# Casting 41 expert weight pieces to bfloat16 in memory ahead of their loads, building the last expert's one-hot tiles early, and spreading the last norm over three engines

## The diff under test

- 41 of the 384 expert pieces (16 in layer 0, 25 in layer 1; from expert 1 on, per expert `w2` quarters 1 and 3 and `w3` quarter 2) are first copied from memory to memory with a cast to bfloat16, into `moe_half`; their later loads into `wslot` read that copy and cast nothing. The copies are issued on GpSimd's queue in the attention and recurrence stages, before and between the weight loads of the stages, most of them with at most two under way; a wait for all of them stands ahead of the first gather of each layer.
- The one-hot tiles of the last expert are built into `sel` while expert 14 runs, for all 16 tiles, and the tail reads them there, in both layers.
- In the last norm of layer 1, VectorE centres and multiplies by the gain, ScalarE then scales by the reciprocal deviation, and GpSimd adds the bias; before, VectorE did the scale and bias in a second pass. The statistics have six places instead of three.

```diff
--- before.py
+++ after.py
@@ -108,6 +108,17 @@
 
     def __init__(self, src, shape, slot, nth):
         self.src, self.shape, self.slot, self.nth = src, shape, slot, nth
+        self.home = None
+
+
+NHALF = (16, 25)
+
+
+def halved(l):
+
+    tags = [(e_, nm, fg) for e_ in range(1, NE) for nm, fg in (('w2', 1), ('w2', 3))]
+    tags += [(e_, 'w3', 2) for e_ in range(1, NE)]
+    return sorted(tags[:NHALF[l]])
 
 
 def build_program():
@@ -139,6 +150,7 @@
     moe_w2 = din("moe_w2", [2, NE, 4, 128, 4096])
     mrow_d = nc.dram_tensor("mod_rows", [len(MODROWS), D], F32).ap()
     xm_d = nc.dram_tensor("xm_rows", [T, D], BF16).ap()
+    half_d = nc.dram_tensor("moe_half", [sum(NHALF), 128, 4096], BF16).ap()
     y_d = nc.dram_tensor("y", [T, D], F32, kind="ExternalOutput").ap()
     kv_d = nc.dram_tensor("kv_out", [T, 512], F32, kind="ExternalOutput").ap()
     st_d = nc.dram_tensor("st_out", [8, 1024], F32, kind="ExternalOutput").ap()
@@ -222,6 +234,9 @@
                         shape = [P, 4, D] if nm == 'w2' else [P, KC, 512]
                         src = W[l, e_, fg].rearrange("p (a b) -> p a b", b=shape[2])
                         pieces[f'{nm}_{l}_{e_}_{fg}'] = Piece(src, shape, s, held[s])
+                        if (e_, nm, fg) in halved(l):
+                            k = sum(NHALF[:l]) + halved(l).index((e_, nm, fg))
+                            pieces[f'{nm}_{l}_{e_}_{fg}'].home = half_d[k]
                         held[s] += 1
                         j += 1
 
@@ -272,11 +287,34 @@
                 p = pieces[tag]
                 if p.nth > 0:
                     e.wait_ge(w_used[p.slot], p.nth)
-                e.dma_start(out=wslot(p), in_=p.src).then_inc(w_full[p.slot], 16)
+                if p.home is None:
+                    e.dma_start(out=wslot(p), in_=p.src).then_inc(w_full[p.slot], 16)
+                else:
+                    e.dma_start(out=wslot(p), in_=p.home.rearrange("p (a b) -> p a b", b=p.shape[2])).then_inc(w_full[p.slot], 16)
                 issued[0] += 1
                 if tag == last:
                     return
 
+
+        half_st = [sem(f'half_st{i}') for i in range(2)]
+        nhalf = [0]
+
+        def halve(e, n, paced):
+
+            for _ in range(n):
+                k = nhalf[0]
+                l = 0 if k < NHALF[0] else 1
+                e_, nm, fg = halved(l)[k - sum(NHALF[:l])]
+                W = {'w1': moe_w1, 'w3': moe_w3, 'w2': moe_w2}[nm]
+                if paced and k >= 2:
+                    e.wait_ge(half_st[k % 2], 16 * (k // 2))
+                e.dma_start(out=half_d[k], in_=W[l, e_, fg]).then_inc(half_st[k % 2], 16)
+                nhalf[0] += 1
+
+        def halves_there(e):
+
+            for i in range(2):
+                e.wait_ge(half_st[i], 16 * ((nhalf[0] + 1 - i) // 2))
 
         sa, sv, sg = sem('act_step'), sem('dve_step'), sem('pool_step')
         stage_end = sem('stage_end')
@@ -584,7 +622,7 @@
         gT = m_r.alloc('gT', [P, 2, NE], F32)
         idxT = m_r.alloc('idxT', [P, 2, NE], F32)
         idxI = m_r.alloc('idxI', [P, 2, NE], U32)
-        fst = m_r.alloc('ffn_st', [P, 3, 8], F32)
+        fst = m_r.alloc('ffn_st', [P, 6, 8], F32)
         selT = [m_r.alloc(f'selT{i}', [P, GRP * 2, 128], BF16) for i in range(2)]
         yg1 = m_r.alloc('yg1', [P, GRP, 2, D], BF16)
         l1_r = over(m_r)
@@ -607,16 +645,18 @@
         fewb = rt_r.alloc('fewb', [P, 4], BF16)
         yg = [ex_r.alloc('yg0', [P, GRP, 2, D], BF16), yg1]
         sel = ex_r.alloc('sel', [P, NT, 256], BF16)
+        selL = sel.rearrange("p t (k c) -> p t k c", k=2)
         xgT = [ex_r.alloc(f'xgT{i}', [P, 8, 256], BF16) for i in range(2)]
         hid = [ex_r.alloc(f'hid{i}', [P, 4, 256], BF16) for i in range(2)]
         s1 = [ex_r.alloc(f'silu{i}', [P, 256], F32) for i in range(2)]
 
         per = {'tr': NT, 'xt': NT, 'lg': NT, 'sub': 1, 'exp': 1, 'affn': 2, 'atr': 2, 'cnt': 45, 'tot': 15, 'tie': 2, 'toff': 1, 'tkn': 1,
-               'soff': 1, 'slot': 1, 'str': 1, 'split': 6, 'gi': NE, 'gie': 3 * NE, 'selb': NT * NE, 'gat': 2 * NE, 'gev': 2 * NE,
-               'hmm': 16 * NE, 'silu': 16 * NE, 'hid': 16 * NE, 'stb': NT * NGRP, 'smm': 2 * NT * NGRP,
+               'soff': 1, 'slot': 1, 'str': 1, 'split': 6, 'gi': NE, 'gie': 3 * NE, 'selb': NT * NE, 'stl': NT, 'gat': 2 * NE, 'gev': 2 * NE,
+               'hmm': 16 * NE, 'silu': 16 * NE, 'hid': 16 * NE, 'stb': NT * (NGRP - 1), 'smm': 2 * NT * NGRP,
                'sadd': 2 * NT * NGRP, 'ymm': 3 * NE, 'yev': 4 * NE}
         msem = {k: sem(f'moe_{k}') for k in per}
         xm_st, xg_ld = sem('xm_st'), [sem(f'xg_ld{i}') for i in range(2)]
+        tl_sc = sem('tl_sc')
         tl_mean, tl_sq, tl_std, tl_nrm, tl_z = (sem(f'tl_{k}') for k in ('mean', 'sq', 'std', 'nrm', 'z'))
 
         def moe_at(l):
@@ -865,13 +905,18 @@
             def scatter(g, tc):
                 i = g * NT + tc
                 mem = members(g)
-                e.wait_ge(*q('stb', i + 1))
+                if g < NGRP - 1:
+                    e.wait_ge(*q('stb', i + 1))
+                    st = selT[tc % 2]
+                else:
+                    e.wait_ge(*q('stl', tc + 1))
+                    st = selL[:, tc]
                 for dh in range(2):
                     e.wait_ge(*free[6 + dh])
                     if tc == 0:
                         e.wait_ge(*q('yev', 4 * (mem[-1] + 1)))
                     for k in range(2 * len(mem)):
-                        mm = e.matmul(ps[6 + dh], selT[tc % 2][:, k, :], yg[mem[0] // 2 % 2][:, mem[k // 2] % 2, k % 2, dh * 512:(dh + 1) * 512],
+                        mm = e.matmul(ps[6 + dh], st[:, k, :], yg[mem[0] // 2 % 2][:, mem[k // 2] % 2, k % 2, dh * 512:(dh + 1) * 512],
                                       start=k == 0, stop=k == 2 * len(mem) - 1)
                     mm.then_inc(msem['smm'], 1)
                     free[6 + dh] = q('sadd', 2 * i + dh + 1)
@@ -1145,15 +1190,20 @@
 
             def spread(tc):
                 n = NT * l + tc
-                s = fst[:, tc % 3, :]
+                s = fst[:, tc % 6, :]
                 e.wait_ge(tl_mean, n + 1)
                 e.activation(out=tsq, in_=xres[:, tc, :], func=AF.Square, bias=s[:, 2:3], scale=1.0 / 32, accum_out=s[:, 3:4]).then_inc(tl_sq, 1)
                 e.wait_ge(tl_sq, n + 1)
                 e.activation(out=s[:, 6:7], in_=s[:, 3:4], func=AF.Sqrt, bias=LN_EPS, scale=1.0).then_inc(tl_std, 1)
 
             if l == 1:
-                for tc in range(NT):
-                    spread(tc)
+                for t in range(NT + 2):
+                    if t < NT:
+                        spread(t)
+                    if t >= 2:
+                        tc = t - 2
+                        e.wait_ge(tl_nrm, NT + tc + 1)
+                        e.activation(out=xres[:, tc, :], in_=xres[:, tc, :], func=AF.Copy, scale=fst[:, tc % 6, 4:5]).then_inc(tl_sc, 1)
                 return
             e.wait_ge(cols_ok, 2)
             for kind, n in TAIL0:
@@ -1437,6 +1487,12 @@
                                           scalar2=idxT[:, k % 2, mem[k // 2]:mem[k // 2] + 1], op0=ALU.add, op1=ALU.is_equal)
                 ins.then_inc(msem['stb'], 1)
 
+            def selL_build(tc):
+                for k in range(2):
+                    ins = e.tensor_scalar(out=selL[:, tc, k, :], in0=iota128, scalar1=float(128 * tc), scalar2=idxT[:, k, NE - 1:NE],
+                                          op0=ALU.add, op1=ALU.is_equal)
+                ins.then_inc(msem['stl'], 1)
+
             def scatter_add(g, tc, s=None):
                 i = g * NT + tc
                 for dh in range(2):
@@ -1496,6 +1552,11 @@
                         sel_build(e_ + 2)
                     if e_ + 2 < NE and fg == 1:
                         slot_values(e_ + 2)
+                    if e_ == NE - 2:
+                        if fg == 0:
+                            e.wait_ge(*q('gie', 3 * NE))
+                        for tc in range(4 * fg, 4 * fg + 4):
+                            selL_build(tc)
                 e.wait_ge(*q('ymm', 3 * (e_ + 1)))
                 for jc in range(2):
                     for dh in range(2):
@@ -1505,19 +1566,19 @@
                                                scalar=gT[:, jc, e_:e_ + 1], in1=g5[:, dh * 512:(dh + 1) * 512], op0=ALU.mult,
                                                op1=ALU.mult).then_inc(msem['yev'], 1)
             e.wait_ge(row_ld['f'], 32 * (l + 1))
-            for t in range(NT + 3):
-                if t < NT:
-                    selT_build(NGRP - 1, t)
-                if 1 <= t <= NT:
+            for t in range(1, NT + 3):
+                if t <= NT:
                     tc = t - 1
-                    s = fst[:, tc % 3, :]
+                    s = fst[:, tc % 6, :]
+                    if l == 1 and tc >= 6:
+                        e.wait_ge(tl_sc, tc - 5)
                     scatter_add(NGRP - 1, tc, s)
```

(25 more changed lines are left out.)

## The program it belongs to

```python
def expert_choice_moe(x, router_w, w1, w3, w2):
    """Expert-choice routing within each request's token set: each expert picks its top-C tokens."""
    B, T, D = x.shape
    cap = EC_FACTOR * T // N_EXPERTS
    aff = jax.nn.softmax((x @ router_w).astype(jnp.float32), axis=-1)
    gate, idx = lax.top_k(jnp.swapaxes(aff, 1, 2), cap)
    xg = jax.vmap(lambda xb, ib: xb[ib])(x, idx)
    hid = jax.nn.silu(jnp.einsum('becd,edf->becf', xg, w1)) * jnp.einsum('becd,edf->becf', xg, w3)
    yg = jnp.einsum('becf,efd->becd', hid, w2) * gate[..., None].astype(x.dtype)
    return jax.vmap(lambda ib, yb: jnp.zeros((T, D), yb.dtype).at[ib.reshape(-1)].add(yb.reshape(-1, D)))(idx, yg)

# per layer l (0: attention and RG-LRU, 1: gMLP), for context (xp) and latent (xs) tokens:
        xp = layer_norm(ALPHA * xp + mp[2] * op, ln_mix_g[l], ln_mix_b[l])
        fp = expert_choice_moe(modulate(xp, mp[3], mp[4]), router_w[l], moe_w1[l], moe_w3[l], moe_w2[l])
        xp = layer_norm(ALPHA * xp + mp[5] * fp, ln_ffn_g[l], ln_ffn_b[l])
```

## The kernel as it stood

| what | value |
|---|---|
| median of 3 runs | 3506.99 us (3496.72 to 3539.23) |
| profiled execution, its own time | 3525.92 us |
| its span (slowest core, core 7) | 3524.4 us |
| spans of the 8 cores | 3478.4 to 3524.4 us |
| mean granted clock, cores 0 to 3 / 4 to 7 | 0.868, 0.866, 0.892, 0.893 / 0.813, 0.814, 0.811, 0.813 |
| busy on core 7: PE / DVE / ACT / POOL | 81% / 49% / 23% / 10% |
| GpSimd's DMA queue | 459.96 MB, 77.6% of the 16 engines' span |
| memory read / written (chip counters of the page) | 933.59 MB / 21.03 MB |

### Profiler output for the unedited kernel

The page is one execution under the profiler, slowest core; times in us unless marked ns, Lnnn a source line. Parts: engine busy times, 40 slices in busy tenths (PEclk is TensorE's granted clock), DMA queues, the critical chain, the costliest instruction groups (busy, mean ns, idle before and its releaser), DMA issues.

```text
span 3524.4 us, 49746 instructions; the slowest of 8 cores (3478.4 to 3524.4 us)
## 1 busy us (share of the span) xinstructions
PE 2857.9 (81%) x17360; PEld 1693.2 (48%) x17360; DVE 1729.5 (49%) x4388; ACT 801.5 (23%) x1433; POOL 357.8 (10%) x593
## 2 busy tenths in 40 slices
PE   3866563788788899999988856689999999999993
PEld 2442232555555556555534323455655655565550
DVE  0657876533434333434456578543433344333448
ACT  3576551111011011010135644111111111111102
POOL 2300001111111111111000000111111111111000
PEclk9998795989999988878877767677888788887785
DMA  9528556999999999999950124699999999999972
GB/s 198 111 33 120 90 144 132 173 174 175 176 176 173 176 175 175 176 176 174 173 83 13 24 66 103 137 176 173 176 174 175 176 175 176 174 175 174 176 120 96
DMA packets 122091, 514.68 MB, mean 146 GB/s; under 512 B 14758, under 2 KB 52964, under 8 KB 72316
## 3 DMA queue, kind: packets, MB, share of 16 engines
q0 software_dynamic: 104304, 459.96, 77.6%
q1 hardware_dynamic: 17548, 51.54, 4.4%
HBM read 933.59 MB, written 21.03 MB: 271 GB/s over the span
## 4 chain that ended last, share of the span: by engine, by line
PE 38%; DMA 37%; DVE 10%; issue 7%; ACT 6%; POOLq 1%; POOL 1%; DVEq 0%; SPq 0%; ACTq 0%
DMA wslot<-moe_w 35%; PE ps L925 8%; PE ps L874 8%; PE ps L939 7%; PE ps L918 7%; PE ps L976 2%; DVE hit L1402 1%; POOLq L288 1%; PE ps L490 1%; PE ps L885 1%; DVE xres L1448 1%; PE ps L745 1%; PE ps L667 1%; DMA xres<-x_in 1%; DVE xres L1531 1%
## 5 line engine op out<-in xcount | busy, mean ns | idle before, releaser
L925 PE MATMUL ps<-xgT,wslot 128*128 128x256 bf16 x4096 | 632.9, 307 | 183.4 <-DMA wslot<-moe_w 183.2
L1485 DVE TENSOR_TENSOR hid<-silu,ps 128x256 bf16<-128x256 f32 x512 | 215.4, 421 | 994.4 <-ACT silu L1142 994.1
L918 PE MATMUL ps<-xgT,wslot 128*128 128x256 bf16 x4096 | 627.4, 305 | 6.4 <-ACT xgT L1134 2.7
L874 PE MATMUL ps<-yg,selT 128*128 128x512 bf16 x2048 | 578.1, 430 | 62.8 <-DVE xres L1448 45.3
L1142 ACT ACTIVATE silu<-ps 128x256 f32<-128x256 f32 x512 | 196.2, 383 | 1868.4 <-PE ps L925 1868.4
L925 PEld LDWEIGHTS ps<-xgT,wslot 128*128 128x128 bf16 x4096 | 441.0, 109 | 297.8 <-issue 205.9
L939 PE MATMUL ps<-wslot,hid 128*128 128x512 bf16 x2048 | 551.7, 420 | 19.0 <-DVE hid L1485 19.0
L1446 DVE SCALAR_TENSOR_TENSOR xres<-xres,ps 128x512 f32<-128x512 f32 x512 | 348.9, 687 | 341.2 <-PE ps L874 340.7
L918 PEld LDWEIGHTS ps<-xgT,wslot 128*128 128x128 bf16 x4096 | 442.7, 109 | 116.5 <-issue 23.5
L275 POOL DMA_DIRECT2D wslot<-moe_w x384 | 207.2, 540 | 2060.5 <-PE ps L918 998.4
L874 PEld LDWEIGHTS ps<-yg,selT 128*128 128x128 bf16 x2048 | 208.7, 106 | 365.5 <-issue 312.7
(11 more groups left out here) (256 smaller groups left out, 2401.8 us busy)
## 6 DMA issues: line engine op xcount, KB each, us to landing
wslot<-moe_w POOLq DMA_DIRECT2D x384, 1024.0 KB, 37.5
wslot<-mod_w POOLq DMA_DIRECT2D x24, 1024.0 KB, 11.9
xst<-x_in SPq DMA_DIRECT2D x4, 2048.0 KB, 12.3
xres<-x_in SPq DMA_DIRECT2D x16, 512.0 KB, 3.9
xm_rows<-xm_tok SPq DMA_DIRECT2D x32, 256.0 KB, 2.1
y<-xres SPq DMA_DIRECT2D x16, 512.0 KB, 2.6
wslot<-w_in POOLq DMA_DIRECT2D x4, 1024.0 KB, 9.0
kv_out<-kvst SPq DMA_DIRECT2D x16, 256.0 KB, 2.1
```

The lines of the kernel that those rows point to most:

```text
L874: mm = e.matmul(ps[6 + dh], selT[tc % 2][:, k, :], yg[mem[0] // 2 % 2][:, mem[k // 2] % 2, k % 2, dh * 512:(dh + 1) * 512], start=k == 0, ...
L918: mm = e.matmul(ps[b][:, 0:256], wslot(p1)[:, dc, fc * 128:(fc + 1) * 128], xgT[e_ % 2][:, dc, :], start=dc == 0, stop=dc == KC - 1)
L925: mm = e.matmul(ps[b][:, 256:512], wslot(p3)[:, dc, fc * 128:(fc + 1) * 128], xgT[e_ % 2][:, dc, :], start=dc == 0, stop=dc == KC - 1)
L1485: e.tensor_tensor(out=hid[fg % 2][:, fc, :], in0=s1[fc % 2], in1=ps[4 + fc % 2][:, 256:512], op=ALU.mult).then_inc(msem['hid'], 1)
```

## Measured

Run time went down by 2.5%.

The changed kernel takes 3414.6 us (median of 4 runs, 3413.57 to 3420.65). The kernel before, run once more, took 3535.85 us; with the three runs shown ahead its median is 3521.42 us. The ratio is 0.9754, with a 95% interval of 0.9723 to 0.9786: faster by about 2.5%. It leaves out the kernel before's two slow runs (3535.85 and 3539.23 us). The forecast was 3435 us (3380 to 3488).

What follows compares the result with a forecast made beforehand. Weight transfers filling the DMA queues bound both expert phases, TensorE close behind, and VectorE layer 1's tail; 20 + 30 + 22 + 5 - 5 = 72 us, from 3507 to 3435 us, range 3380 to 3488.

Steps and rivals of the forecast that it cites:

- The price of a piece: Expert phases: a float32 piece costs 6.0 us, a bfloat16 one about 3; 41 x 3 = 123 us in all.
- TensorE can't follow: Expert phases: TensorE needs 60 to 68 us per expert, so only 20 us gained in layer 0, 30 in layer 1.
- The copies cost 5 us: Stretches of low DMA share: the 41 casts, by four ahead of layer 1's weights and row-load contention, may cost 5 us.
- The last norm gives 22 us: VectorE-bound tail of layer 1: one pass (20.6 us) and selT (6.5 us) go, some 5 us lag: minus 22.
- The tail of layer 0 gives 5 us: Tail of layer 0, after its expert phase: the change gives 5 us.
- -50 for the phases: Expert phases: gains of 20 us in layer 0 and 30 in layer 1, limited by TensorE.
- -27 for the tails: Tails of both layers: 22 us off layer 1's and 5 off layer 0's.

## Afterwards

### Why the total came out as forecast, with most of its terms mis-sized

**Main cause.** The time falls because 41 weight loads read half the bytes while the DMA engines are what the expert phases wait for. With the copies made but every load still reading float32, the kernel took 3529.8 us, ratio 1.0118 (1.0055 to 1.0181) to the kernel before; without any copies, but with the rest of the change, it took 3489.86 us, ratio 0.997 (0.9924 to 1.0016). With the copies read, the two expert phases (each from its first SiLU to its last) are 44 and 73 us shorter per core, 117 us in all, and making the copies costs 33 us ahead of layer 0's first SiLU. These are means over the 8 cores, against cores 2 and 3 before, whose granted clock was 0.89 as against 0.81 to 0.87 on the others. The rest of the change made the slowest core's last stage, from the last SiLU to the end, 2 us longer (94.1 us against 91.7): the early one-hot tiles take about 5 us off it, and the norm on three engines puts 7 on.

**The price of a piece: right, as a size.** The forecast put a float32 piece at 6.0 us of full DMA time and a bfloat16 one at about 3 us, 123 us for 41 pieces. At 175 GB/s written an expert of twelve 1.05 MB pieces takes 71.9 us; at 189.5 GB/s (from 900 to 1200 us 189 on core 4 of the changed kernel and 190 on core 2), with two of them in bfloat16, 66.4 us. The ten float32 ones are 59.9 of that, so a bfloat16 piece takes about 3.25 us, and 41 x 2.74 = 112 us, against the 117 measured. Both rates read nearly the same from memory, 350 and about 347 GB/s: a price by bytes read fits. Whether the missing cast has a part in it isn't shown, since every bfloat16 load here both reads half and casts nothing. By the Trainium skill, HBM Reference, Specifications (TRN2), two cores share one domain and each gets about 358 GB/s when both stream; the traces agree in size, with 350 and 347. The forecast laid these pieces out wrongly (three per expert, with `w3`, over experts 1 to 5 and 1 to 8; they are two `w2` quarters, over experts 1 to 8 and 1 to 13), which moves no time in the sum of the loads, but asks less of TensorE: three pieces would have called for an expert in about 63 us, two call for 66.4.

**"TensorE can't follow": wrong, the largest miss.** The forecast let the phases gain only 20 and 30 us, since on the slowest core TensorE was busy 377 of 400 us at a granted clock of 0.80, which is 68 us per expert. That row described the clock of one die in this one execution, not the kernel. On cores 2 and 3 of the same profile, at 0.91 to 0.94, TensorE had 16% to spare from 900 to 1200 us and from 2600 to 3000. Core 2 of the kernel before:

```profile
900.00:1200.00 300.00, 250.95 (x1705) 164.05 (x1704) 116.21 (x347) 31.51 (x70) 33.41 (x55) 0.91 1.02 175
```

So an expert needed 60 us of TensorE, below even the new 66.4 us of DMA, and the whole saving arrived. The forecast would have been too low at the clock of 0.80 too. By an estimate from its own 68 us, an expert with two such pieces gains up to 4 us there, and the 41 pieces lie in 21 experts, not in 14: some 80 us, not 50. A run with the copies of layer 1 alone had cores 0 to 3 at a mean clock of 0.79, and they took 3420.8 to 3434.4 us; in two runs of the kernel before, on the same chip, the four cores of a die at 0.78 to 0.80 took 3510.0 to 3529.7. There is no trace of these three runs, so this is read from spans alone. A granted clock of 0.80 over 400 us in which TensorE hardly paused lies between its two levels, 1.2 and 2.4 GHz (0.5 and 1.0): the trace's clock records of core 7 say 0.8125 for 1963 us of its span. The Trainium skill, TensorE: Matmul & The Clock Gate, Seeing it yourself, tells of a peak-current limiter that takes a whole die to 13/16, or 0.8125, once three of its cores run dense matmuls. The value agrees. But the drop doesn't always come, nor always to the whole die, and there the measurement decides: no core of the profiled execution of the changed kernel has such a record, with all eight at work; in that of the kernel without copies all four cores of one die have them; and in that of the kernel before cores 0 and 1 have them for 595 and 601 us, cores 2 and 3 of the same die not at all. Whether the change makes it rarer wasn't tested. What it cost before: on cores 4 and 5, at 0.80 in layer 0, that phase took 1183 and 1182 us instead of 1168, so about 15 us.

**"The copies cost 5 us": wrong, they cost 33 us.** They were judged by the light DMA share of the mixer stages. But a copy from memory to memory takes longer than a load: with two under way GpSimd could issue the next one about every 10 us, not every 6. It reads 2.1 MB and writes 1.05 MB, and 3.15 MB in 10 us is 315 GB/s, at a DMA share of 0.87 (226 to 256 us). At the 350 GB/s of the phases it would be 9 us, so a price by reads and writes together fits. And the five copies issued during the rotary stage, from 91 to 115 us, use the same DMA engines as everything else. This is the chain of the changed kernel on its slowest core, start and length in us:

```profile
133.01 0.61 ACT kvst L1060
133.69 27.41 DMA kv_out<-kvst
161.18 0.61 ACT kvst L1060
161.86 6.97 DMA kv_out<-kvst
168.91 0.61 ACT kvst L1060
169.58 5.31 DMA kv_out<-kvst
```

The first of these 256 KB stores takes 27.4 us; in the kernel before the median was 2.1. Its staging buffer isn't free until it lands, so ScalarE, then VectorE's `vtok`, then TensorE wait. When the next stage begins (the attention scores, first matmul at 195.9 us now and 165.7 on core 7 before), only those five copies have been issued, and 30 us of this core's delay are there; at the recurrence stage (264.9 against 228.8) it is 36, and at the experts 39. So the five early copies cost the most of it. GpSimd's own rows show the rate of the later, paced ones (start, length, and in brackets the wait ahead):

```profile
226.04 0.49 POOL L311 DMA_DIRECT2D moe_half<-moe_w  x1 [27.72 <-DMA moe_half<-moe_w]
236.06 0.49 POOL L311 DMA_DIRECT2D moe_half<-moe_w  x1 [9.53 <-DMA moe_half<-moe_w]
246.16 0.49 POOL L311 DMA_DIRECT2D moe_half<-moe_w  x1 [9.61 <-DMA moe_half<-moe_w]
```

With only the 25 copies of layer 1 left, layer 0's experts started at 615.8 us, as before, and their phase took 46 us longer than with all 41: the sixteen of layer 0 pay for little more than themselves. The 25 of layer 1 cost nothing that the mean over the cores shows: the stretch between the phases took 438.4 us before, 439.4 with all copies, 439.5 with those of layer 1 alone and 438.9 with none. But the cores spread wider, from 429.6 to 446.8 us with all copies against 435.6 to 440.2 with none, and the slowest core has 443.7. Its chain runs through several of these copies from 1782 us on and through the small `spw` load queued behind them, which lands in 19.1 us (16 on cores 2 and 3 before). Why the mean hardly shows it was not followed further.

**"The last norm gives 22 us": wrong for the slowest core.** One pass and the tiles did leave VectorE, but on five of eight cores the remaining pass grew from 1285 to about 3040 ns. Slowest core of the changed kernel, one tile after another (start, length in us):

```profile
3352.94 1.15 ACT L1206 ACTIVATE xres<-xres,ffn_st 128x1024 f32<-128x1024 f32 x1 [1.74 <-DVE xres L1592]
3354.23 2.35 POOL L1717 TENSOR_TENSOR xres<-xres,ffn_lnb 128x1024 f32<-128x1024 f32 x1 [2.47 <-ACT xres L1206]
3354.61 3.04 DVE L1592 SCALAR_TENSOR_TENSOR xres<-xres,ffn_st,ffn_lng 128x1024 f32<-128x1024 f32 x1
3357.75 1.15 ACT L1206 ACTIVATE xres<-xres,ffn_st 128x1024 f32<-128x1024 f32 x1 [1.74 <-DVE xres L1592]
3359.04 2.35 POOL L1717 TENSOR_TENSOR xres<-xres,ffn_lnb 128x1024 f32<-128x1024 f32 x1 [2.47 <-ACT xres L1206]
3359.43 3.04 DVE L1592 SCALAR_TENSOR_TENSOR xres<-xres,ffn_st,ffn_lng 128x1024 f32<-128x1024 f32 x1
```

GpSimd's addition starts 0.38 us before VectorE's pass and ends at 3356.58; the pass then needs 1.07 us more and ends at 3357.65. As it takes 1.285 us alone, it can hardly have moved during the addition. The period of a tile is 4.81 us, where the two full passes and the tiles had needed 4.78 (core 7 of the kernel before). On core 0 of the same execution it is the other way round:

```profile
3348.75 9.94 POOL L1717 TENSOR_TENSOR xres<-xres,ffn_lnb 128x1024 f32<-128x1024 f32 x3
...
3351.65 1.52 DVE L1592 SCALAR_TENSOR_TENSOR xres<-xres,ffn_st,ffn_lng 128x1024 f32<-128x1024 f32 x1
...
3354.94 1.53 DVE L1592 SCALAR_TENSOR_TENSOR xres<-xres,ffn_st,ffn_lng 128x1024 f32<-128x1024 f32 x1
```

There GpSimd never pauses, an addition takes 3.3 us (9.94 for three), VectorE's pass 1.53, and the period is 3.30 us. From the start of the last `w2` matmul the first kind of tail takes 85.5 to 85.7 us, the second 66.4 to 67.3, and before it was 82.6 to 83.6. So most of the forecast gain was there on three cores (-16 us), and the slowest core got nothing. With the norm back as two passes on VectorE, and the early tiles kept, all cores took 77.9 to 78.8 us and the kernel 3397.64 us, ratio 0.9732 (0.9694 to 0.977). The Trainium skill, SBUF — State Buffer, Who interferes with whom, says that a VectorE instruction with two inputs in SBUF contends with a GpSimd instruction that reads SBUF, that the shared ports are an exclusive lock, and that issue order decides who blocks; both kinds of tail agree with it.

The start of the tail shows which kind a core gets. On core 4, a slow one, GpSimd's first addition starts 0.10 us before VectorE's second pass:

```profile
3339.81 2.34 POOL L1717 TENSOR_TENSOR xres<-xres,ffn_lnb 128x1024 f32<-128x1024 f32 x1 [53.99 <-ACT xres L1206]
3339.91 3.32 DVE L1592 SCALAR_TENSOR_TENSOR xres<-xres,ffn_st,ffn_lng 128x1024 f32<-128x1024 f32 x1
```

On core 0, a quick one, it starts 0.16 us after it:

```profile
3335.39 1.28 DVE L1592 SCALAR_TENSOR_TENSOR xres<-xres,ffn_st,ffn_lng 128x1024 f32<-128x1024 f32 x1
3335.55 3.34 POOL L1717 TENSOR_TENSOR xres<-xres,ffn_lnb 128x1024 f32<-128x1024 f32 x1 [55.32 <-ACT xres L1206]
```

The traces of all four kernels with the norm on three engines (the changed one, and those without copies, with copies never read and with copies of layer 1 alone) go this way on all their 32 cores: 17 have the slow kind, and there the addition starts before the second pass or at most 0.03 us after it; 15 have the quick kind, and there it starts at least 0.15 us after it. In each kernel three to six of the eight cores have the slow kind, so the slowest core is likely to be one of them.

**"The tail of layer 0 gives 5 us": not seen.** The stretch between the phases is 438.4 us before and 439.4 after; and 438.9 in the kernel without copies, which has the early tiles alone. Which work sets the end of that stretch once the tiles are gone from it was not followed.

**The sum.** Terms of -50 for the phases, +5 for the copies and -27 for the tails made -72; measured as means over the cores they are -117, +33 and -5, and with 1 us for the stretch between the phases -88 in all. Misses of 67 us one way and of 28 and 22 the other partly cancelled. On the slowest core, which sets the time, they cancelled almost wholly: against cores 2 and 3 before it has -115 for the phases, +40 until the first expert, +5 between the phases and +2 at the end, -68. That the total came near is therefore luck and no evidence for the steps. The forecast also started from 3507 us, the median of three runs between 3496.72 and 3539.23 us; where all cores of the kernel before had a mean clock of about 0.89, in eight runs on the chip of the experiments, it took 3486.7 to 3491.85 us. What sets which of the two engines starts first in the tail is open; no run changed that order.

### What to carry to other kernels

Where loads with a cast hold the DMA engines at full share, count bytes read, and count a copy from memory to memory as its reads plus its writes: it pays in full only where the stretch that holds it has no store or load that something waits for, and the engines' mean share doesn't tell that; look for small transfers on other queues whose buffers are reused. Take a compute engine's headroom from several cores, not from the slowest one of one execution, since its clock may be the reason that it is the slowest. Before moving an elementwise pass with two operands from VectorE to GpSimd, ask what VectorE runs at that moment: if it also reads two operands from SBUF, they may take turns, as they did here.

### What the runs showed of the hardware that was not expected

- A pair of passes, one on VectorE (1.285 us alone) and one on GpSimd (2.33 us alone), settles within three tiles into one of two rhythms and keeps it until the last tiles: 4.81 us per tile with 3.04 and 2.35, or 3.30 us with 1.53 and 3.3. Cores of one execution differ, by which of the two engines starts first at the beginning.
- Memory-to-memory copies with a cast, two at a time, run at about one per 10 us for 2.1 MB read and 1.05 MB written, against 6.0 us for the same cast into SBUF.
- With 7% more matmuls in the same 300 us (1823 on core 4, from 900 to 1200 us, against 1705 on core 2 before) the granted clock was no lower: 0.95 against 0.91 (0.94 on core 3 before).
